# A routed layer of 32 experts: no gather for a 33rd expert, and the turned activation copied in two halves

**Profile.** One profiled execution on the slowest core, in us unless ns is written; L12 is line 12 of the kernel. 1 busy time (PEld: TensorE's weight loads), 2 busy tenths in 40 slices (PEclk: granted clock), 3 DMA queues, 4 the chain that ended last, 5 costly groups with the idle time before them and its releaser, 6 DMA issues.

```text
span 1209.4 us, 14632 instructions
## 1 busy us (share of the span) xinstructions
PE 1173.2 (97%) x6304; PEld 589.1 (49%) x6304; DVE 357.7 (30%) x710; ACT 285.4 (24%) x424; POOL 154.0 (13%) x60
## 2 busy tenths in 40 slices
PE   8999999999999999999999999999999999999996
PEld 8988888786333333333333333333333333333332
DVE  6647932353222222222222222222222222222223
ACT  6855544433111111111111111111111111111112
POOL 3552266763000000000000000000000000000000
PEclk9999999999999999999999999999999999999999
DMA  9965345679999999999999999999999999999994
GB/s 325 299 194 159 114 149 191 241 270 407 428 423 427 410 433 433 433 432 428 431 430 431 432 431 432 434 431 432 431 432 431 430 432 432 432 432 434 423 426 196
DMA packets 55004, 453.88 MB, mean 375 GB/s; under 512 B 5424, under 2 KB 26032, under 8 KB 39728
## 3 DMA queue, kind: packets, MB, share of 16 engines
q1 hardware_dynamic: 54816, 453.02, 91.0%
q10 hardware_dynamic: 144, 0.26, 0.1%
HBM read 452.22 MB, written 1.05 MB: 375 GB/s over the span
## 4 chain that ended last, share of the span: by engine, by line
PE 80%; DMA 11%; DVE 4%; ACT 2%; POOL 1%; issue 1%; SPq 0%; DVEq 0%; ACTq 0%
PE ps L962 32%; PE ps L1015 17%; DMA weights<-in_w_gate_up 10%; PE ps L774 9%; PE ps L751 7%; PE ps L904 4%; PE ps L938 2%; PE ps L923 2%; PE ps L940 2%; PE ps L933 2%; PE ps L1003 2%; ACT area_a L1236 1%; DMA ring<-in_w_in 1%; DVE w_lo L1280 1%; POOL w_lo L646 1%
## 5 line engine op out<-in xcount | busy, mean ns | idle before, releaser
L962 PE MATMUL ps<-weights,area_a 128*64 128x512 f32 x2048 | 459.5, 596 | 4.8 <-DMA weights<-in_w_gate_up 4.6
L962 PEld LDWEIGHTS ps<-weights,area_a 128*64 128x64 f32 x2048 | 141.6, 137 | 278.1 <-issue 262.3
L1015 PE MATMUL ps<-weights,area_a 128*64 128x512 f32 x1024 | 226.8, 595 | 15.0 <-ACT area_a L1236 15.0
L646 POOL TENSOR_TENSOR w_lo<-ring,w_hi 128x1024 fp32r<-128x1024 f32 x44 | 138.9, 3157 | 130.0 <-ACT w_hi L1080 119.0
L1524 DVE TENSOR_SCALAR area_a<-ps 128x512 f32<-128x512 f32 x32 | 22.1, 692 | 434.8 <-PE ps L962 434.8
L1015 PEld LDWEIGHTS ps<-weights,area_a 128*64 128x64 f32 x1024 | 70.9, 137 | 150.3 <-issue 131.6
L1544 DVE SCALAR_TENSOR_TENSOR y_lo<-ps,small,y_hi 128x512 fp32r<-128x512 f32 x64 | 48.1, 751 | 219.2 <-ACT y_hi L1239 188.9
L1080 ACT CAST w_hi<-ring 128x2048 fp32r<-128x2048 f32 x43 | 82.0, 1908 | 97.8 <-PE ps L774 61.8
L751 PE MATMUL ps<-a_hi,w_hi 128*128 128x256 f32 x320 | 91.8, 287 | 1.4 <-POOL w_lo L646 0.8
L751 PE MATMUL ps<-a_lo,w_hi 128*128 128x256 f32 x320 | 90.5, 283 | 0.0
L751 PE MATMUL ps<-a_hi,w_lo 128*128 128x256 f32 x320 | 90.5, 283 | 0.0
(11 more groups left out here) (158 smaller groups left out, 994.1 us busy)
## 6 DMA issues: line engine op xcount, KB each, us to landing
weights<-in_w_gate_up SPq DMA_DIRECT2D x50, 4096.0 KB, 30.1
weights<-in_w_down SPq DMA_DIRECT2D x25, 4096.0 KB, 31.4
weights<-in_w_gate_up SPq DMA_DIRECT2D x27, 2048.0 KB, 12.4
ring<-in_w_in SPq DMA_DIRECT2D x31, 1024.0 KB, 6.6
weights<-in_w_down SPq DMA_DIRECT2D x13, 2048.0 KB, 11.7
ring<-in_w_conv_out SPq DMA_DIRECT2D x4, 1024.0 KB, 5.0
ring<-in_w_attn_out SPq DMA_DIRECT2D x4, 1024.0 KB, 5.0
ring<-in_w_out SPq DMA_DIRECT2D x4, 1024.0 KB, 5.0
```

What stands on the lines that cost most here:

```text
L646: pool.tensor_tensor(w_lo[n % AHEAD][:, UNIT // 2:], ring[n % RING][:, UNIT // 2:], w_hi[n % AHEAD][:, UNIT // 2:].bitcast(F32), ALU.subtr ...
L962: mm = pe.matmul(ps[h * SLOTS:(h + 1) * SLOTS, GATE + b, :], xg_t[:, 2 * (u % 2) + r2, (u // 2) * SLOTS:(u // 2 + 1) * SLOTS], cols[:, h], ...
L1015: return pe.matmul(ps[h * SLOTS:(h + 1) * SLOTS, Y0 + n, :], act_t[:, r2, v * SLOTS:(v + 1) * SLOTS], buffer_of(it, GU_UNITS + v, turn)[:, ...
```

**Starting point.**

- time, median of 3 (lowest, highest): 1210.71 us (1210.36, 1210.81)
- the profiled execution: time, span: 1211.29 us, 1209.4 us
- TensorE products (PE) busy: 1173.2 us, 97%
- VectorE, ScalarE, GpSimd busy: 357.7, 285.4, 154.0 us
- traffic from 500 to 1000 us: 432 GB/s
- TensorE's granted clock: 0.998
- TensorE waiting for gate-and-up loads: 4.6 us in 6 waits, the longest 0.9 us

**Reference program.**

```python
def moe(hn, router_w, router_b, w_gate_up, b_gate_up, w_down, b_down):
    logits = (hn @ router_w + router_b).astype(jnp.float32)
    top_val, top_idx = lax.top_k(logits, TOP_K)          # TOP_K = 4, N_EXPERTS = 32
    top_w = jax.nn.softmax(top_val, axis=-1).astype(hn.dtype)
    ...
    def expert_block(args):
        xb, e = args
        gu = xb @ w_gate_up[e] + b_gate_up[e]
        gate = jnp.minimum(gu[:, :D_FF], SWIGLU_LIMIT)
        up = jnp.clip(gu[:, D_FF:], -SWIGLU_LIMIT, SWIGLU_LIMIT)
        act = (up + 1.0) * (gate * jax.nn.sigmoid(SWIGLU_ALPHA * gate))
        return act @ w_down[e] + b_down[e]

    ys = lax.map(expert_block, (xs, block_expert)).reshape(n_slots, d) * slot_w[:, None]
    out = jnp.zeros((n + 1, d), hn.dtype).at[slot_tok].add(ys)
    return out[:n]
```

**Change tried.** The last of the 32 experts (a plain number 31; in the second pass the number is in a register, and nothing is skipped) leaves out the gather, the turn, the one-hot matrix and the bias pick of a following expert, and the waits on them. The copy of the turned activation is two copies of 256 columns in every expert; TensorE waits for the first ahead of the down products, and for the second ahead of the second half of the products of the first down unit.

```diff
--- before.py
+++ after.py
@@ -432,6 +432,13 @@
         def buffer_of(it, u, turn=None):
             return buffers[BUFFER_ORDER[place(it, u, turn)[0]]]
 
+        def gathers(r, e):
+
+            return e + 1 if isinstance(r, int) else r * (EXPERTS + 1) + e
+
+        def is_last(it):
+            return isinstance(it, int) and it == EXPERTS - 1
+
         def in_parts(it, u):
 
             return isinstance(it, int) and it == EXPERTS - 1 and u in LAST_IN_PARTS
@@ -941,7 +948,7 @@
                                  start=False, stop=True, skip_group_check=True)
 
             def start(r):
-                g = r * (EXPERTS + 1) + 1
+                g = gathers(r, 0)
                 gather(g, r * EXPERTS)
                 flip_gathered(g)
                 if isinstance(r, int):
@@ -949,7 +956,7 @@
 
             def body(r, e, turn=None):
                 it = r * EXPERTS + e
-                g = r * (EXPERTS + 1) + e + 1
+                g = gathers(r, e)
                 first_expert = isinstance(it, int) and it == 0
 
                 if not first_expert:
@@ -984,11 +991,11 @@
                     mm.then_inc(unit_used, 1)
                     if u == 0 and first_expert:
                         flip_weights()
-                    if u == 1:
+                    if u == 1 and not is_last(it):
                         if first_expert:
                             pe.wait_ge(logit_step, 2)
                         gather(g + 1, it)
-                    if u == 2:
+                    if u == 2 and not is_last(it):
                         flip_gathered(g + 1)
 
                 if first_expert:
@@ -1017,8 +1024,9 @@
                                      buffer_of(it, GU_UNITS + v, turn)[:, lo:lo + HALF],
                                      start=(v == 0 and r2 < 2), stop=(v == 1 and r2 >= 2), skip_group_check=True)
 
-                pe.wait_ge(act_t_ready, it + 1)
-                pe.wait_ge(xg_t_ready, g + 1)
+                if not is_last(it):
+                    pe.wait_ge(xg_t_ready, g + 1)
+                pe.wait_ge(act_t_ready, 2 * it + 1)
                 for v in range(DOWN_UNITS):
                     parts = in_parts(it, GU_UNITS + v)
                     if parts:
@@ -1027,11 +1035,13 @@
                             for r2 in range(2):
                                 down(v, r2, n)
                     wait_expert_unit(pe, it, GU_UNITS + v, turn)
-                    if v == 1 and isinstance(r, int):
+                    if v == 1 and isinstance(r, int) and not is_last(it):
                         pe.wait_ge(pick_ready, g + 1)
                         pe.wait_ge(scat_ready, it + 1)
                     if v == 0:
                         for q in range(2):
+                            if q == 1:
+                                pe.wait_ge(act_t_ready, 2 * it + 2)
                             for n in range(2):
                                 for h in range(2):
                                     mm = down(v, 2 * q + h, n)
@@ -1221,19 +1231,24 @@
 
             def body(r, e):
                 it = r * EXPERTS + e
-                g = r * (EXPERTS + 1) + e + 1
+                g = gathers(r, e)
                 used = it * EXPERT_UNITS + N_MIX
-                act.wait_ge(gathered, g + 1)
-                act.copy(xg_sb, ps[:, XG, :]).then_inc(xg_ready, 1)
+                if not is_last(it):
+                    act.wait_ge(gathered, g + 1)
+                    act.copy(xg_sb, ps[:, XG, :]).then_inc(xg_ready, 1)
                 act.wait_ge(gate_ready, it + 1)
                 act.activation(sig_sb, gate_sb, ACT.Sigmoid, scale=SWIGLU_ALPHA).then_inc(sig_ready, 1)
                 if isinstance(it, int) and it == EXPERTS - 1:
                     load_root_table()
                 act.wait_ge(unit_used, used + GU_UNITS)
-                act.wait_ge(xg_flipped, g + 1)
-                act.copy(xg_t, ps[:, XG_T, :].rearrange("p (c s) -> p c s", c=4)).then_inc(xg_t_ready, 1)
+                if not is_last(it):
+                    act.wait_ge(xg_flipped, g + 1)
+                    act.copy(xg_t, ps[:, XG_T, :].rearrange("p (c s) -> p c s", c=4)).then_inc(xg_t_ready, 1)
                 act.wait_ge(act_flipped, it + 1)
-                act.copy(act_t, ps[:, ACT_T, :].rearrange("p (c s) -> p c s", c=4)).then_inc(act_t_ready, 1)
+                for q in range(2):
+                    act.copy(act_t[:, 2 * q:2 * q + 2, :],
+                             ps[:, ACT_T, 2 * q * P:2 * (q + 1) * P].rearrange("p (c s) -> p c s", c=2)).then_inc(
+                                 act_t_ready, 1)
                 act.wait_ge(slot_weighed, it + 1)
                 act.wait_ge(y0_summed, it + 1)
                 act.activation(y_hi[:, 0, :], ps[:, Y0, :], ACT.Copy, scale=w_slot[:, 0:1]).then_inc(y_hi_ready, 1)
@@ -1494,7 +1509,7 @@
 
             def start(r):
                 if not isinstance(r, int):
-                    dve.wait_ge(gathered, r * (EXPERTS + 1))
+                    dve.wait_ge(gathered, gathers(r, 0) - 1)
                     dve.wait_ge(stored, r * (2 * TT * 16))
                     dve.wait_ge(scattered, r * (2 * TT))
                     dve.memset(scat_sb[:].bitcast(F32), 0.0)
@@ -1510,10 +1525,11 @@
 
             def body(r, e):
                 it = r * EXPERTS + e
-                g = r * (EXPERTS + 1) + e + 1
+                g = gathers(r, e)
                 used = it * EXPERT_UNITS + N_MIX
                 dve.wait_ge(gathered, g)
-                next_tokens(e + 1)
+                if not is_last(it):
+                    next_tokens(e + 1)
                 if not (isinstance(it, int) and it == 0):
                     dve.wait_ge(scat_flipped, it)
                 for t in range(TT):
@@ -1532,7 +1548,8 @@
                 dve.wait_ge(up_ready, it + 1)
                 dve.scalar_tensor_tensor(out=act_sb, in0=up_sb, scalar=1.0, in1=gate_sb, op0=ALU.add,
                                          op1=ALU.mult).then_inc(act_ready, 1)
-                pick_bias(e + 1)
+                if not is_last(it):
+                    pick_bias(e + 1)
                 dve.wait_ge(scat_flipped, it + 1)
                 dve.tensor_reduce(w_slot[:], ps[:, SCAT_T, 0:SEQ], AX_X, ALU.add).then_inc(slot_weighed, 1)
                 dve.tensor_scalar(scat_sb[:], ps[:, SCAT_T, 0:SEQ].rearrange("p (t s) -> p t s", t=TT), 0.0, None,
```

**Effect.** Change in run time: -0.34%.

| | before | after |
|---|---|---|
| time, median of 8 (lowest, highest) | 1211.06 us (1210.36, 1212.01) | 1206.88 us (1206.56, 1208.39) |
| the profiled execution's span | 1209.4 us | 1205.2 us |
| TensorE waiting for gate-and-up loads | 4.6 us, 6 waits | 9.1 us, 16 waits |

The ratio is 0.9966, with a 95% interval of 0.9956 to 0.9976: 4.2 us faster by the medians, 2.9 to 5.3 us by the interval.

A forecast was written before the change was run, and what follows sets the result against it. Weight traffic at about 432 GB/s bounds it until a load landed at 1123.24 us, then TensorE's own chain and handovers. Savings of 2.40 and 0.64 us sum to 3.04 us, 1210.71 to 1207.67; predicted 1207.6 us, range 1206.2 to 1208.9.

The forecast's parts named there:

- the largest term: Last expert: the gather (1.72 us) and the turn (0.68 us) go off TensorE's chain, together 2.40 us.
- The step that nothing ahead of the last awaited load counts: Experts up to the load landed at 1123.24 us: half copies' lead of about 0.2 us each is taken back at the next load.
- The bias pick and the copies of gathered rows: Last expert: these were beside the chain, so leaving them out gives nothing.
- The copies in halves behind the load: Three experts after the landing: TensorE may start behind the first half, 0.21 us sooner each, 0.64 us in all.
- The loads allowed it: Last expert's third gate-and-up load: lands at 1177.17 us, TensorE comes at 1177.20 us; level, so a small wait may come.
- the expert's other loads were as tight: Last expert's other loads: similarly tight against TensorE's arrival, within a microsecond.
- The way to no gain: Last expert's loads land some 2.2 us later than in the trace, TensorE waits, and time stays near 1210.5 us.
- earlier release of buffers in the early experts may fill small dips: Early experts: buffers released earlier may fill small dips in the weight traffic and give some tenths of a microsecond.

**Why the prediction was right, and where a step of it failed.**

The time lay in the range (1206.88 us against 1207.6 forecast, 1206.2 to 1208.9), and the largest term was right. The step that nothing ahead of the last awaited load counts failed, by about 1 us.

**Main cause: the products of a 33rd expert are gone from the end.** TensorE waits for a gate-and-up load in the 30th expert for the last time; from there to the end the chain is its own work and its handovers. The prediction took 1.72 us for the gather and 0.68 us for the turn off that chain, 2.40 us. With this part of the change alone the kernel took 1208.93 us against 1211.00 us, 2.1 us less, and in its trace the time behind that load fell by 2.3 us. That is half of the whole gain of 4.2 us, and its largest part (by the interval this part alone gave 0.7 to 2.9 us). The bias pick and the copies of gathered rows were forecast to give nothing; no run took them apart.

**The copies in halves behind the load: right in kind and size.** A half was put at 373 ns from two other sizes and took 375 ns, and three of them at 0.64 us. From the awaited load to the end, the kernel with the gather left out took 83.8 us with whole copies and 83.1 us with halves in the last three experts. By the medians those two kernels lie 0.46 us apart, which is within the scatter of their runs, so the size rests on the traces.

**The loads allowed it.** The prediction saw TensorE arrive at the third gate-and-up load of the last expert level with its landing, with a small wait possible. In the changed kernel it arrived 0.3 us after the landing and did not wait. That the expert's other loads were as tight, within a microsecond, was a misreading without effect: the first of them landed 3.0 us before TensorE came to it at 1169.13 us. The way to no gain, that the last expert's loads come later, did not happen.

**The failed step: "copying the turned activation in halves in all experts up to there should only lengthen TensorE's waits".** For most experts it does just that. With the gather left out, halves in the last three experts alone gained 2.53 us, and halves in the last 27 gained 2.60 us, while TensorE's waits for loads went from 3.9 to 8.7 us. But in the first experts the queue of loads holds little more than the load under way, since the next one waits for a buffer that TensorE is reading: in the kernel before the load issued at 357.39 us landed 9.2 us later, and the one that TensorE awaits in the 30th expert 39.8 us after its issue. At about 357 us the next load was issued 2.3 to 2.5 us ahead of the first completion of the load before it in the four kernels with whole copies in the first experts (of eight traced: before, after and six experiments), and the step between the two landings was 0.2 to 0.9 us longer than at full rate. In the four kernels with halves there it was issued 2.8 us ahead, and the step was longer by 0.00 to 0.07 us. The Trainium skill, in DMA: Bandwidth & Descriptors under "Anatomy of one DMA — SWDGE (gpsimd) path", puts a fixed cost of about 2 us on a transfer that GpSimd issues, most of it in its completion. These loads are issued by SyncE, and no run here takes such a cost apart. Nor is 2.8 us a limit for every load: the one issued at 377.25 us in the kernel before was 2.40 us ahead, and its step was 4.92 us, against 4.89 us at full rate. Why the load at 357 us needs more is open.

What the queue loses there is hardly made up, since the traffic runs nearly flat out from then to the awaited load. The means of the four traces with whole copies in the first experts and of the four with halves show it: at 307 us, ahead of the first copy of a turned activation (317 us), the loads of those with halves were complete 0.4 us earlier, which is scatter; at 356 us still 0.4 us, at 366 us 1.2 us, and the awaited load 1.1 us (TensorE went on from it at 1122.8 to 1124.2 us, and at 1121.3 to 1122.9 us). The traces so put the gain at 0.7 to 0.8 us. In the times it is shown by a pair: with the gather out, halves in the first five and the last three experts gave 1207.16 us (5 runs), halves in the last 27 experts 1208.24 us (11 runs), and four of the five are below the fastest of the eleven. The prediction named this ("earlier release of buffers in the early experts may fill small dips") but gave it some tenths and left it out of its sum, and it is 1.1 us in that pair. By the loads' first completions the kernels with halves lost 0.53 us less in the step at 360 us, in the means of four, and 0.33 us less from 399 to 419 us. The second is not clean: the changed kernel itself lost 1.87 us there, as much as any with whole copies.

Two runs fit this less well. With halves in the first 29 experts alone the kernel should have gained this 1.1 us and took 1210.67 us against 1211.00 us, 0.3 us less; with halves in all experts and the 33rd gather kept it should have gained 1.7 us and gained 1.1 us. In both traces the stretch from the last expert's down products to the first read of their sums was 0.3 us longer than in the kernels before and after, from a cause that was not found, and both intervals (0.7 us slower to 1.5 us faster, 0.1 us slower to 2.1 us faster) still hold what was due. The size of the gain in the first experts is thus less sure than its being there.

**The sum.** 2.1 us (gather and turn) + 0.5 us (late halves) + 1.1 us (early halves) = 3.7 us, against 4.2 us measured with an interval of 2.9 to 5.3. The missing half microsecond is inside that interval and was not followed further; by the means of the runs, the pair for the early halves is 1.6 us apart and not 1.1.

**What to carry to other kernels.**

Where a stream of loads bounds the middle and an engine bounds the end, as here, a saving counts in two places: behind the last load that is waited for, and wherever the queue runs short because a load's issue waits for a buffer. In all other places it only becomes a longer wait. So look in the first rounds of the stream, where the queue is still filling, for dips in the traffic (here 398 to 418 GB/s from 355 to 370 us in the four kernels with whole copies there and 419 to 427 in the four with halves, with 432 as the steady rate), and compare the issue of each load with the landing of the one before it. A last round that still prepares a next one costs its full products if nothing else bounds the end.

**What the runs showed of the hardware.**

The load that TensorE waits for is complete when the slowest of 16 DMA engines is, and that engine trailed the first by 2.6 to 3.9 us in the eight traces (3.5 us in the kernel before, 2.7 us in the one after). The trail changes in single steps and is kept between them: in the kernel before the last completion slipped by 0.9 us between two loads at 462 and 472 us, while the first completion kept its pace. The steps come late too: 1.4 us at 521 us with halves in the first five and the last three experts, and 0.5 to 0.8 us at about 1026 us in the three kernels without the gather and with whole copies in the first experts. The Trainium skill has it in DMA: Bandwidth & Descriptors, under "Why a DMA increments its semaphore by 16 and not by 1": the semaphore counts engines "that finish independently". These traces agree, with the 2.6 to 3.9 us above.

It can account for part of the spread of 1 to 3 us between executions of one kernel here, and it shows why a single pair of traces misleads: of the 1.1 us by which the awaited load landed earlier in the profiled execution after, the first completion had only 0.3 us (1119.77 against 1119.45 us), and the rest was the slowest engine's.
